# A three-block transformer kernel: values first by token tiles, and one projection left unsplit in fp32

## The edit

The plan, and with it the load order, begins the second block with `v2`, puts `up` ahead of the scores, `za` ahead of the turned scores and `gates2.0` ahead of the product with the values. `v2` is multiplied by token tiles: `values_by_tiles` runs tile 0 through both chunks, then turns tile 1, then runs tile 1. In norm 4 VectorE's additions, diagonals, moves and rests and ScalarE's splits stand in another order, and VectorE's `feed` of the second values chunk comes between the tiles. The two chunks of `uu0` are unsplit; `first_input_by_tiles` multiplies them as fp32 by 128 tokens at a time, tile 0 before tile 1 is turned and tile 1 after, and in norm 5 the rests of tile 0 move behind the second diagonal.

```diff
@@ -266,19 +266,19 @@
 
     plan_norm()
     w = a["w_in_2"][0]
+    plan_linear("v2", w, 512, "act", 2048)
     plan_linear("q2", w, 512, "act", 1024)
     plan_linear("k2", w, 512, "act", 1536)
     plan_rotate(2)
-    plan_linear("v2", w, 512, "act", 2048)
+    plan_linear("up", w, 512, "act", 0)
     plan_scores(2)
-    plan_linear("up", w, 512, "act", 0)
     plan_linear("zp", w, 512, "act", 512)
+    plan_linear("za", w, 512, "act", 2560)
     plan_turns(2)
-    plan_linear("za", w, 512, "act", 2560)
+    plan_linear("gates2.0", w, NT, "act", 3072)
     plan.job("pv2", "act")
     plan.split("attn2.0")
-    for j in range(2):
-        plan_linear(f"gates2.{j}", w, NT, "act", 3072 + j * NT)
+    plan_linear("gates2.1", w, NT, "act", 3072 + NT)
     plan.job("pool", "dve")
     for j in range(2, 4):
         plan_linear(f"gates2.{j}", w, NT, "act", 3072 + j * NT)
@@ -294,7 +294,7 @@
         plan_norm()
         w = a["w_in_3"][l]
         for j, name in ((3, "uu"), (0, "cg"), (2, "vv")):
-            plan_linear(f"{name}{l}", w, 512, "dve" if name == "vv" else "act", j * 512)
+            plan_linear(f"{name}{l}", w, 512, "dve" if name == "vv" else "act", j * 512, unsplit=(l, name) == (0, "uu"))
         plan.job(f"lrur{l}", "act")
         plan.job(f"lrui{l}", "act")
         for j, name in ((1, "bg"), (4, "gg")):
@@ -804,9 +804,14 @@
                     for j in range(2):
                         changed()
                         half_squares(t, j, twice)
+                    if twice and t == 1:
+                        split(f"norm{n}.00", 0, 4, slice(0, P))
                     root(t, 1, twice)
-                for t in range(T):
-                    turned_split(n, t)
+                if twice:
+                    split(f"norm{n}.01", 4, 8, slice(0, P))
+                else:
+                    turned_split(n, 0)
+                turned_split(n, 1)
                 if twice:
                     stream_roots()
 
@@ -832,7 +837,7 @@
                                    scale=0.125).then_inc(evac["act"], 1)
                 for q, sc in enumerate((scores_of(k, 0), sc1)):
                     if k == 2 and q == 1:
-                        feed(last_chunk("zp") + 1)
+                        feed(last_chunk("za") + 1)
                     act.wait_ge(sem("max_ready"), 2 * k + q + 1)
                     for m in range(8):
                         ins = act.activation(sc[:, m, :], sc[:, m, :], ACT.Exp, bias=mx[:, 8 * q + m:8 * q + m + 1],
@@ -996,18 +1001,19 @@
                 norm_of_product(2 * l + 1, f"wout{l}")
                 ffn(*DENSE[l])
                 norm_of_ffn(2 * l + 2, *DENSE[l], twice=l == 1)
+            copy_job("v2", vt, turn=False)
             copy_job("q2", qT)
             copy_job("k2", kT)
-            copy_job("v2", vt, turn=False)
-            feed(last_chunk("up") + 2)
+            copy_job("up", upad[:, :, PADS:PADS + S])
+            feed(last_chunk("zp") + 2)
             score_exps(2)
-            copy_job("up", upad[:, :, PADS:PADS + S])
             copy_job("zp", kq[0], ACT.Silu)
+            copy_job("za", kq[1], ACT.Silu)
             turn_scores(2)
-            copy_job("za", kq[1], ACT.Silu)
+            gate_job(2, 0)
             apply_scores(2)
             split_attn("attn2", 0)
-            for j in range(3):
+            for j in range(1, 3):
                 gate_job(2, j)
             job("gates2.3")
             split_attn("attn2", 1)
@@ -1315,20 +1321,23 @@
                                              op0=ALU.mult, op1=ALU.mult).then_inc(sem("xn_ready"), 1)
                 evac_turned(n, 0, 0, scale, shift)
                 evac_turned(n, 0, 1, scale, shift)
-                if n != 8:
+                if n not in (5, 8):
                     rest_turned(n, 0, 0)
                 dve.wait_ge(chunk_used, last_chunk(f"{name}.1") + 1)
                 add_half(ps[:, 1:2, :], 1, 1, gate, g)
                 dve.wait_ge(sem("half_changed"), tally["half"])
                 dve.sem_inc(evac["dve"], 1)
-                if n != 8:
+                if n == 8:
+                    dve.sem_inc(evac["dve"], 1)
+                elif n != 5:
                     rest_turned(n, 0, 1)
-                else:
-                    dve.sem_inc(evac["dve"], 1)
                 scale_diagonal(1, None if g is None else base + 8)
                 if n == 8:
                     dve.scalar_tensor_tensor(out=xn[:, 1, :], in0=x[:, 1, :], scalar=rstd[:, 1:2], in1=gain,
                                              op0=ALU.mult, op1=ALU.mult).then_inc(sem("xn_ready"), 1)
+                if n == 5:
+                    rest_turned(n, 0, 0)
+                    rest_turned(n, 0, 1)
                 if n != 8:
                     feed(last_chunk(f"{name}.1") + 3)
                 evac_turned(n, 1, 0, scale, shift)
@@ -1371,21 +1380,37 @@
                 add(0, 0)
                 add(0, 1)
                 mean_of(slice(0, 1), base + per)
-                add(1, 0)
-                scale_diagonal(0, None if g is None else base + 4)
+                if g is None:
+                    add(1, 0)
+                    scale_diagonal(0)
+                else:
+                    scale_diagonal(0, base + 4)
+                    add(1, 0)
                 add(1, 1)
                 mean_of(slice(1, 2), base + 3 * per)
+                tally["squared"] += 4 * per
                 evac_turned(n, 0, 0, scale, shift)
-                scale_diagonal(1, None if g is None else base + 8)
-                tally["squared"] += 4 * per
-                dve.sem_inc(sem("ffn_read"), 1)
-                evac_turned(n, 0, 1, scale, shift)
-                evac_turned(n, 1, 0, scale, shift)
-                rest_turned(n, 0, 0)
-                rest_turned(n, 0, 1)
-                rest_turned(n, 1, 0)
-                evac_turned(n, 1, 1, scale, shift)
-                rest_turned(n, 1, 1)
+                if g is None:
+                    scale_diagonal(1)
+                    dve.sem_inc(sem("ffn_read"), 1)
+                    evac_turned(n, 0, 1, scale, shift)
+                    evac_turned(n, 1, 0, scale, shift)
+                    rest_turned(n, 0, 0)
+                    rest_turned(n, 0, 1)
+                    rest_turned(n, 1, 0)
+                    evac_turned(n, 1, 1, scale, shift)
+                    rest_turned(n, 1, 1)
+                else:
+                    evac_turned(n, 0, 1, scale, shift)
+                    rest_turned(n, 0, 0)
+                    scale_diagonal(1, base + 8)
+                    dve.sem_inc(sem("ffn_read"), 1)
+                    rest_turned(n, 0, 1)
+                    feed(at3[k] + 3 * steps + 2)
+                    for half in range(2):
+                        evac_turned(n, 1, half, scale, shift)
+                    for half in range(2):
+                        rest_turned(n, 1, half)
                 if g is not None:
                     scale_stream(0)
 
@@ -1718,13 +1743,13 @@
                                 taken=(((0, 2, 0), (0, 2, 1)), ((0, 4),)) if l == 0 else ((), ()))
                 ffn(*DENSE[l])
                 norm_of_ffn(2 * l + 2, *DENSE[l], gbc[:, 1, :], gs[:, 0:8], sh[:, 0:8], g=final_g if l == 1 else None)
-            for name in ("q2", "k2"):
+            for name in ("v2", "q2", "k2"):
                 feed(last_chunk(name) + 1 + AHEAD)
             rope(2)
-            feed(last_chunk("up") + 2)
+            feed(last_chunk("zp") + 2)
             mask_and_max(2, 0)
             mask_and_max(2, 1)
-            feed(last_chunk("zp") + 1)
+            feed(last_chunk("za") + 1)
             for q in range(T):
                 probs(2, q)
             for name in ("zp", "za"):
@@ -2076,6 +2101,48 @@
                                 mod_sum(*part)
                             turn_norm(n, 0, src)
 
+            def values_by_tiles(n, src):
+
+
+                free("v2")
+                ps, c0 = bank("v2"), plan.jobs["v2"][1]
+                for t in range(T):
+                    toks = slice(t * P, (t + 1) * P)
+                    if t == 1:
+                        turn_norm(n, 1, src)
+                    for ch in range(2):
+                        c = At(c0 + ch)
+                        ready(f"norm{n}.{t}{ch}")
+                        pe.wait_ge(rests_done, c.placed())
+                        for k in range(4):
+                            wcols = slice(k * NT, (k + 1) * NT)
+                            ins = three(ps[:, t, :], hTh[:, 4 * ch + k, toks], hTl[:, 4 * ch + k, toks], head[:, c.split, wcols],
+                                        rest[:, c.split, wcols], (ch, k) == (0, 0), (ch, k) == (1, 3))
+                        if t == 1:
+                            ins.then_inc(chunk_used, 1)
+
+            def first_input_by_tiles(n, src):
+
+
+                free("uu0")
+                ps, c0 = flat4(bank("uu0")), plan.jobs["uu0"][1]
+                for t in range(T):
```

(38 more changed lines are left out.)

## What the kernel has to compute

```python
x = first_block(...)                       # two layers; ends with rms_norm(x, final_g)
# second block, one layer
h = rms_norm_2(x, g_norm) * (1 + scl) + shift
u_pool, z_pool, q, k, v, z_attn, m_pool, m_attn = split(h @ w_in)
y_pool = multiscale_pool(u_pool, w_pool_grp, pool_scale) * silu(z_pool) @ w_pool_up
y_attn = moba_attention(rope(q), rope(k), v) * silu(z_attn) @ w_attn_up
x = rms_norm_2(x + gate * ((sigmoid(m_pool) * y_pool + sigmoid(m_attn) * y_attn) @ w_out), g_final)
# third block, first layer: the recurrent mixer
h = rms_norm_3(x, norm_mix)
c_gate, b_gate, v, u, g = split(h @ w_in)
uc = causal_conv(u) + b                    # then a gated linear recurrence over uc
```

## The kernel as it stood

| | us |
|---|---|
| median of 3 runs | 2467.7 (2466.01 to 2467.9) |
| the profiled execution, its own time | 2469.24 |
| its span in the trace | 2467.1 |
| TensorE matmul busy | 2371.2 (96%) |
| VectorE busy | 1936.6 (78%) |
| ScalarE busy | 1409.6 (57%) |

### Profiler output for the unedited kernel

One profiled execution on the slowest core, in us unless ns is written; L12 is line 12 of the kernel. 1 busy time (PEld: TensorE's weight loads), 2 busy tenths in 40 slices (PEclk: granted clock), 3 DMA queues, 4 the chain that ended last, 5 costly groups with the idle time before them and its releaser, 6 DMA issues.

```text
span 2467.1 us, 31252 instructions
## 1 busy us (share of the span) xinstructions
PE 2371.2 (96%) x12615; PEld 2037.9 (83%) x12615; DVE 1936.6 (78%) x1864; ACT 1409.6 (57%) x1402; POOL 17.4 (1%) x33
## 2 busy tenths in 40 slices
PE   4989999999999899899999989999999999999998
PEld 4987788888888899798888978888888888888886
DVE  6997878788797665775444769898989898989897
ACT  2653433645543454454434557777777777777776
POOL 0000000000000000000000000000000000000000
PEclk9998999999999999899999999999999999999999
DMA  9556889444598445455555439999999999999996
GB/s 345 188 180 239 315 294 345 154 137 155 191 348 281 153 151 180 150 167 179 188 188 188 160 131 366 351 364 352 362 351 365 352 361 352 361 349 365 351 363 217
DMA packets 434773, 653.02 MB, mean 265 GB/s; under 512 B 20144, under 2 KB 323888, under 8 KB 434624
## 3 DMA queue, kind: packets, MB, share of 16 engines
q1 hardware_dynamic: 432592, 644.63, 76.1%
q0 software_dynamic: 2032, 6.33, 0.8%
HBM read 649.82 MB, written 1.05 MB: 264 GB/s over the span
## 4 chain that ended last, share of the span: by engine, by line
PE 90%; DVE 6%; ACT 2%; issue 1%; DMA 1%; SPq 0%; ACTq 0%; DVEq 0%
PE pair L2010 27%; PE pair L2012 27%; PE pair L2011 27%; PE pair L2040 3%; PE tb L2211 2%; PE pair L2392 1%; DVE rest L1140 1%; PE pair L2126 1%; DMA raw<-in_ada_w 1%; DVE aw L1509 1%; DVE gat L1159 1%; PE tb L2089 1%; DVE hT L1259 1%; ACT aw L720 0%; PE pair L2139 0%
## 5 line engine op out<-in xcount | busy, mean ns | idle before, releaser
L1140 DVE TENSOR_TENSOR rest<-raw,head 128x2048 fp32r<-128x2048 f32 x542 | 1239.9, 2291 | 291.3 <-ACT head L691 275.5
L691 ACT ACTIVATE head<-raw 128x2048 fp32r<-128x2048 f32 x542 | 1035.6, 1912 | 320.6 <-PE pair L2012 282.1
L2010 PE MATMUL pair<-head,hTh 128*128 128x512 f32 x1664 | 666.5, 401 | 7.5 <-DVE hTl L1214 3.9
L2012 PE MATMUL pair<-head,hTl 128*128 128x512 f32 x1664 | 651.3, 391 | 0.0
L2011 PE MATMUL pair<-rest,hTh 128*128 128x512 f32 x1664 | 650.4, 391 | 0.0
L2010 PEld LDWEIGHTS pair<-head,hTh 128*128 128x128 f32 x1664 | 313.6, 188 | 73.6 <-issue 9.7
L2012 PEld LDWEIGHTS pair<-head,hTl 128*128 128x128 f32 x1664 | 313.3, 188 | 66.7
L2011 PEld LDWEIGHTS pair<-rest,hTh 128*128 128x128 f32 x1664 | 314.0, 189 | 61.9 <-issue 1.2
L2010 PE MATMUL pair<-hTh,head 128*128 128x256 f32 x1104 | 315.8, 286 | 15.9 <-issue 7.7
L2011 PE MATMUL pair<-hTl,head 128*128 128x256 f32 x1104 | 313.8, 284 | 0.0
L2012 PE MATMUL pair<-hTh,rest 128*128 128x256 f32 x1104 | 313.6, 284 | 0.0
(11 more groups left out here) (305 smaller groups left out, 1751.6 us busy)
## 6 DMA issues: line engine op xcount, KB each, us to landing
raw<-in_moe_w_gate SPq DMA_DIRECT2D x224, 512.0 KB, 5.2
raw<-in_moe_w_up SPq DMA_DIRECT2D x224, 512.0 KB, 6.9
raw<-in_moe_w_down SPq DMA_DIRECT2D x224, 512.0 KB, 5.7
raw<-in_w_in SPq DMA_DIRECT2D x152, 512.0 KB, 4.7
raw<-in_ada_w SPq DMA_DIRECT2D x96, 512.0 KB, 5.7
raw<-in_w_ffn_in SPq DMA_DIRECT2D x88, 512.0 KB, 5.5
raw<-in_w_ffn_out SPq DMA_DIRECT2D x44, 512.0 KB, 5.4
raw<-in_w_out SPq DMA_DIRECT2D x40, 512.0 KB, 4.5
```

Source lines behind the costliest of these rows:

```text
L691: act.activation(head[:, c.split, :], raw[:, c.raw, :], ACT.Copy).then_inc(heads_done, 1)
L1140: dve.tensor_tensor(rest[:, c.split, :], raw[:, c.raw, :], head[:, c.split, :].bitcast(F32), ALU.subtract).then_inc(rests_done, 1)
L2010: pe.matmul(out_, lh, rh, start=start, stop=False, skip_group_check=True)
L2012: return pe.matmul(out_, ll, rh, start=False, stop=stop, skip_group_check=True)
```

## A guess before measuring

TensorE's work plus its gaps was taken to bound the kernel (busy 2371.2 of 2467.1 us). 2.4 + 11.4 - 3.7 = 10.1 us slower: 2477.8 against the median, own range 2474.5 to 2483, full range 2471 to 2485.

## Timing with the edit

Run time stayed within half a per cent, up by 0.38%.

The changed kernel takes 2477.93 us (median of 5 runs, 2477.04 to 2479.3) against 2467.7 for the kernel before in the same session: 10.2 us slower, a ratio of 1.0038 [1.0028, 1.0049]. Forecast: 2477.8. The profiled execution took 2479.3 us with a span of 2477.2.

What follows compares the result with a forecast made beforehand.

Steps and rivals of the forecast that it cites:

- Part 2: Moved projections: gates2.1 waits 9.65 us for VectorE's rest, then starts at half clock (1.78); 11.4 us lost, 9.65 to 13.4.
- the rests in time: Rival at gates2.1: VectorE has its rests before waiting for pv2, so no wait there; 2466.4 us, chance 0.15.
- Part 1: Norm 4 and values by tiles: v2 waits twice on VectorE's chain; 2.4 us lost, bounds 1.8 and 5.3.
- that the clock stays full over this 2.6 us gap: Between v2's two tiles: TensorE keeps full clock over the gap, taken from 449.9 to 452.5, idle 2.4 us.
- the values hide the norm: Rival at norm 4: tile 0's halves come near 831.5, so the norm's part gains 1.5; 2473.9 us, chance 0.06.
- Part 3: Norm 5, uu0 unsplit by tiles: tile 1's turning is covered, cg0 waits for its rest; 3.7 us gained, 2.1 to 5.
- the forecast's lower bound of 2.1: Norm 5, uu0: the gain if the clock falls in the 2.4 us gap before tile 0, 1.7 us given back.

Runs made afterwards that it cites:

- e1: The changed kernel with VectorE making the first two weight rests of gates2.1 ahead of its wait for pv2: 2466.19 us, ratio 0.9994 to the kernel before.
- e9: The changed kernel, VectorE's order unchanged, with 42 unread identity multiplications on TensorE ahead of gates2.1: 2482.08 us, ratio 1.0057 to the kernel before.
- e5: e1 plus unread identity multiplications on TensorE in the three waits of the second block's first norm (norm 4): 2466.70 us, ratio 0.9997 to the kernel before.
- e3: The kernel before with only uu0 unsplit, in fp32, by token tiles: 2466.75 us, ratio 0.9995 to the kernel before.
- e2: e1 with uu0 split again, so the kernel before plus the values by tiles and the moved projections: 2471.07 us, ratio 1.0012.
- e8: The kernel before with only unread multiplications on TensorE in the waits of norms 4 and 5: 2462.81 us, ratio 0.9981.
- e6: e5 with the unread multiplications also in the waits of the mixer's norm (norm 5): 2465.31 us, ratio 0.9989 to the kernel before.
- e7: e3 with unread multiplications on TensorE in the waits of both norms, 4 and 5: 2462.57 us, ratio 0.9980 to the kernel before.

## Review

### Why the prediction was right

**Part 2, right: 11.4 forecast, 11.41 in the profile, 11.16 undone by e1.** The forecast took the wait from the timeline of the kernel before, from the end of the product to the first rest, 9.65 us; it is 9.8. The half clock behind it was taken as 1.78; after's `gates2.1` takes 12.90 us, with 0.50 granted in its first 1.75, and 11.59 when TensorE is kept busy (e9), so it is 1.31. With the 0.25 that e1 leaves that is 11.36. That this one wait decides the sign was right too: without it e1 is at 2466.19, where the rival "the rests in time" had 2466.4.

**Part 1, the mechanism right, a term undersized: 2.4 forecast, 4.39 measured.** `v2` begins 10.3 us after the first block's end, forecast 10.25; between the tiles the moves and the subtraction open a wait of 2.4 us (2.6 forecast). The mis-sized term is the half clock: 2.1 us for one quarter of `v2`, and nothing for tile 1, "that the clock stays full over this 2.6 us gap". A quarter at full clock is 2.74, a tile 5.49; the tiles took 8.24 and 7.18 (granted 0.65 and 0.76), 2.75 and 1.69 too long. The row on which the second assumption rested, another gap of 2.4 us at full clock, was one case and not a rule. The rest of the second chunk, forecast as not waited for because the half clock covers it, was not waited for in after and was in e5, 1.09 us. With the clock held the values by tiles lose 2.42 us: they wait on VectorE's chain twice, as forecast. That this equals the 2.4 of the forecast is chance, since the forecast had 2.1 us of half clock in it. The rival that the values hide the norm was also added up wrongly: 2.4 lost less a shift of 3.5 is a gain of 1.1, not 1.5, so its time would be 2474.3.

**Part 3, size right: 3.7 forecast, 3.51 from the pooled product to `cg0` and 3.45 to the recurrence.** Counted as the forecast counts, from the end of `wout2.1` to `cg0`, after takes 19.75 us where before took 23.39, 3.64 less; e3, whose clock was lower behind the wait for the PSUM pair, takes 21.37, 2.02 less, near the forecast's lower bound of 2.1 for that case. `uu0` waits 2.3 us for the shared PSUM pair (2.4 forecast), and `cg0` 0.9 for its rest (about 1). A tile takes 7.25 us (1038.35 to 1045.60) where the rows gave 7.05. The Trainium skill's four passes ("FP8 and Floating Point Precision", section TensorE Precision Notes) gave an estimate of 7.7; the trace lies between, nearer the rows. But the forecast counted as the mixer's gain that the second tile is turned in 1.75 us instead of 3.75 and that the 13.33 us of a `uu0` that began at half clock go (13.23 by its records, 1031.77 to 1045.00). Those are clock and not stall: held up in both kernels, the edit is worth 0.93 us. The part's own range, 2.1 to 5, is about what the runs scattered over (1.5 in e3 against before, 4.9 in e1 against e2).

**Why the sum came out closer than its parts.** 4.39 + 11.41 - 3.45 is 12.35; the profiled execution is 10.1 longer, since the rest of the kernel was 2.25 shorter than in the profile of before, 1.49 of it ahead of the first edit. The change did not do that: the stretch ahead of the first edit, the same in all kernels, ended between 821.7 and 825.4 us (e3 and e8), and outside A, B and C TensorE was busy for 2141.76 us in after and 2145.64 before, with 10937 matmul records in both. The turning in norm 1, untouched, shows one source. One row each of before, after, e1 and e3:

```profile
237.52 3.75 PE L2126 MATMUL pair<-diag,x 128*128 128x128 f32 x16 [1.72 <-DVE diag L1247]
```

```profile
237.29 2.44 PE L2193 MATMUL pair<-diag,x 128*128 128x128 f32 x16 [1.83 <-DVE diag L1253]
```

```profile
236.83 2.02 PE L2194 MATMUL pair<-diag,x 128*128 128x128 f32 x16 [1.84 <-DVE diag L1253]
```

```profile
235.57 2.61 PE L2151 MATMUL pair<-diag,x 128*128 128x128 f32 x16 [1.81 <-DVE diag L1247]
```

The wait ahead is the same 1.7 to 1.8 us each time; the work takes 2.0 to 3.75, at granted clocks from 1.00 (e1) to 0.50 (before). Part 1 was 2.0 us too small, and in the profiles 2.25 us for which the forecast has no term made up for it: that 10.1 lies so near the 10.2 measured is luck. The medians are 10.2 apart as well; which stretches made up for it in the runs without a profile is not shown.

**What stays open.** The "rest" of all five kernels with added multiplications is 0.2 to 2.1 us longer than before's, which is the longest of the others; a part of it lies ahead of the first edit. Whether what is won at one wait is given back by the clock at a later one, or five single profiles fell so, the runs do not tell; e5 and e9 are the cases that ask it.

### What to carry to other kernels

Before a job is moved in front of a wait, look at what the engine that feeds the *next* job has queued behind that same wait: the order of the feeds, one line here, was worth more than everything else in the change. Where a stage waits on one engine's chain, splitting its consumer by tiles made it wait on that chain twice here. Price a stall and the lower clock behind it as two terms, and compare versions with the clock held up in both, since a gain that is mostly clock comes and goes with the execution.

### What the runs showed of the hardware

A wait of the same length is followed by the full clock in one trace and by a lower one in another. At the mixer's norm, where e1 and e3 run the same code, 3.26 us of waiting came ahead of the turning, which took 2.02 us at a granted 1.00 in e1 and 3.38 us at 0.58 in e3. At two other places the wait was 2.4 us: behind the gap of the earlier trace rows the clock was 1.00, as this line of the kernel before shows, and in after's second values tile it was 0.76.

```profile
452.50:458.20 5.70, 5.70 (x48) 5.70 (x49) 5.00 (x7) 2.44 (x2) 0.00 (x0) 1.00 0.01 3
```

The spread of the runs goes with the clock: of the 33 runs of the kernel before beside e5 to e8, the six with a mean granted clock of 0.984 had spans of 2466.8 to 2470.5 us, the three with 0.989 of 2463.5 to 2464.0. The Trainium skill ("TensorE: Matmul & The Clock Gate", section Part 1: The HAM clock gate) says of a kernel's start that the number of matmuls at the lower clock differs from run to run; the rows here show the like behind waits in a kernel's middle.

Multiplications whose result nobody reads, put into waits of 0.9 to 5.0 us, kept the granted clock at 1.00 through all of A and C in e6, e7 and e8. Twenty-one of them took 4.85 us in e5, and the waits that they left were 0.2 to 1.1 us. On the kernel before that was worth 5 us, 0.19% [0.10%, 0.28%], with no part of the change.
